# The last stage of a one-core encoder step: the final multiply-add of four of nine row tiles moved to TensorE and ScalarE, and the first tile's combination announced in two halves

## The diff under test

For tiles 0, 2, 4 and 6 the last pass `x * rstd + b` is left to others: ScalarE makes a diagonal of 1/std, TensorE multiplies the tile by it and adds the row of shifts as a product of one row of ones with that row (`scaled`), into `psum[1]`, and ScalarE copies the result to `yc`, from where it is stored. `scaled(t - 3)` stands behind the products of tile t on TensorE; the copy for tile t - 4 stands at the head of ScalarE's step t, before the diagonals of tile t. The first tile's products are announced once for each half of the columns, and VectorE takes it in halves. The extra products behind tiles 0 and 1 are gone. (A semaphore is also saved, by letting the clearing of the zero rows count on another; not shown.)

```diff
@@ -563,6 +564,8 @@
         ya = [view(r_b + D * t, D) for t in range(TILES)]
         yc = [view(r_a + D * t, D) for t in range(TILES)]
         diag = view(r_w + 1024, 2, 2, P)
+        rstd_diag = view(r_w + 1536, P)
+        by_pe = (0, 2, 4, 6)
         x1c = [view(r_m + D * t, D) for t in range(TILES)]
 
 
...
@@ -816,9 +819,12 @@
 
             for t in range(TILES):
                 r = rows_of(t)
-                sp.wait_ge(s_cy, t + 1)
+                if t in by_pe:
+                    sp.wait_ge(s_fy, by_pe.index(t) + 1)
+                else:
+                    sp.wait_ge(s_cy, t + 1 - len([v for v in by_pe if v < t]))
                 dst = y_prompt[0, t * P:t * P + r, :] if t < LAST else y_sample[0]
-                sp.dma_start(dst, ya[t][0:r]).then_inc(s_yo, 16)
+                sp.dma_start(dst, (yc if t in by_pe else ya)[t][0:r]).then_inc(s_yo, 16)
 
             sp.wait_ge(s_yo, 16 * TILES)
             sp.wait_ge(s_ko[0], 16 * 5)
...
@@ -1270,19 +1276,36 @@
                                           stop=f == FC - 1)
                         last.then_inc(s_yp, 1)
 
-            keep_clock(20)
-            for t in range(TILES):
-                r = rows_of(t)
-                pe.wait_ge(s_dg, t + 1)
-                pe.wait_ge(s_y0[t % 4], 32 * (t // 4 + 1))
-                if t >= 2:
-                    pe.wait_ge(s_gated, t - 1)
+            def scaled(v):
+
+                n = by_pe.index(v)
+                pe.wait_ge(s_fd, n + 1)
+                pe.wait_ge(s_cg, v + 1)
+                if n:
+                    pe.wait_ge(s_fy, n)
                 for hh in range(2):
                     cols = slice(hh * 512, hh * 512 + 512)
-                    mm(psum[2 * (t % 2)][0:r, hh, :], diag[0:r, t % 2, 0, 0:r], ya[t][0:r, cols], start=True, stop=False)
-                    last = mm(psum[2 * (t % 2)][0:r, hh, :], diag[0:r, t % 2, 1, 0:r], yc[t][0:r, cols], start=False, stop=True)
-                last.then_inc(s_crs, 1)
-                if t < LAST:
+                    mm(psum[1][:, hh, :], rstd_diag, ya[v][:, cols], start=True, stop=False)
+                    last = mm(psum[1][:, hh, :], cst[0:1, C_CAUSAL:C_CAUSAL + 128], rows8[0:1, 3, cols], start=False, stop=True)
+                last.then_inc(s_fp, 1)
+
+            keep_clock(20)
+            for t in range(TILES + 1):
+                if t < TILES:
+                    r = rows_of(t)
+                    pe.wait_ge(s_dg, t + 1)
+                    pe.wait_ge(s_y0[t % 4], 32 * (t // 4 + 1))
+                    if t >= 2:
+                        pe.wait_ge(s_gated, t - 1)
+                    for hh in range(2):
+                        cols = slice(hh * 512, hh * 512 + 512)
+                        mm(psum[2 * (t % 2)][0:r, hh, :], diag[0:r, t % 2, 0, 0:r], ya[t][0:r, cols], start=True, stop=False)
+                        last = mm(psum[2 * (t % 2)][0:r, hh, :], diag[0:r, t % 2, 1, 0:r], yc[t][0:r, cols], start=False, stop=True)
+                        if hh == 1 or t == 0:
+                            last.then_inc(s_crs, 1)
+                if t - 3 in by_pe:
+                    scaled(t - 3)
+                if 2 <= t < LAST:
                     keep_clock(2)
 
 
...
@@ -1572,9 +1595,12 @@
 
 
             for t in range(TILES + 2):
+                if t - 4 in by_pe:
+                    act.wait_ge(s_fp, by_pe.index(t - 4) + 1)
+                    A(yc[t - 4], psum[1].rearrange("p a c -> p (a c)"), ACT.Copy).then_inc(s_fy, 1)
                 if t < TILES:
                     if t >= 2:
-                        act.wait_ge(s_crs, t - 1)
+                        act.wait_ge(s_crs, t)
                     for i, w in enumerate((w0, w1)):
                         last = A(diag[:, t % 2, i], ident, ACT.Copy, scale=w[:, t:t + 1])
                     last.then_inc(s_dg, 1)
...
@@ -1584,6 +1610,9 @@
                     act.wait_ge(s_cve, v + 1)
                     A(yc[v][0:r], ya[v][0:r], ACT.Square, bias=fin_nm[0:r, v:v + 1],
                       accum_out=fin_sq[0:r, v:v + 1]).then_inc(s_csq, 1)
+                if t - 3 in by_pe:
+                    act.wait_ge(s_cnm, t - 2)
+                    A(rstd_diag, ident, ACT.Copy, scale=ln_rstd[:, t - 3:t - 2]).then_inc(s_fd, 1)
 
 
         @block.vector
...
@@ -2027,8 +2056,14 @@
                 if t < TILES:
                     r = rows_of(t)
                     x = ya[t][0:r]
-                    dve.wait_ge(s_crs, t + 1)
-                    done(TT(x, psum[2 * (t % 2)][0:r].rearrange("p a c -> p (a c)"), rows8[0:r, int(t == LAST)], ALU.mult), s_gated, t + 1)
+                    if t == 0:
+                        dve.wait_ge(s_crs, 1)
+                        TT(x[:, 0:512], psum[0][:, 0], rows8[:, 0, 0:512], ALU.mult)
+                        dve.wait_ge(s_crs, 2)
+                        done(TT(x[:, 512:1024], psum[0][:, 1], rows8[:, 0, 512:1024], ALU.mult), s_gated, 1)
+                    else:
+                        dve.wait_ge(s_crs, t + 2)
+                        done(TT(x, psum[2 * (t % 2)][0:r].rearrange("p a c -> p (a c)"), rows8[0:r, int(t == LAST)], ALU.mult), s_gated, t + 1)
                     done(STT(x, x1c[t][0:r], ALPHA, x, ALU.mult, ALU.add, accum_out=fin_nm[0:r, t:t + 1]), s_cacc, t + 1)
                     done(TS(fin_nm[0:r, t:t + 1], fin_nm[0:r, t:t + 1], -1.0 / D, None, ALU.mult), s_cve, t + 1)
                 v = t - 2
...
@@ -2037,7 +2072,8 @@
                     dve.wait_ge(s_cnm, v + 1)
                     x = ya[v][0:r]
                     done(STT(x, x, fin_nm[0:r, v:v + 1], rows8[0:r, 2], ALU.add, ALU.mult), s_cg, v + 1)
-                    STT(x, x, ln_rstd[0:r, v:v + 1], rows8[0:r, 3], ALU.mult, ALU.add).then_inc(s_cy, 1)
+                    if v not in by_pe:
+                        STT(x, x, ln_rstd[0:r, v:v + 1], rows8[0:r, 3], ALU.mult, ALU.add).then_inc(s_cy, 1)
 
 
         @block.gpsimd
```

More of the change, by code:

```diff
@@ L342, in stream_step @@
         s_hH, s_wH, s_wL = sem("block_h_high"), sem("weights_high"), sem("weights_low")
-        s_gu, s_sg, s_g1, s_a, s_at, s_aH, s_aL, s_yp, s_ye, s_ys = [sem(n) for n in
-            ("gate_up_ready", "gate_sig", "gate_silu", "act_ready", "act_turned", "act_high", "act_low",
+        s_gu, s_sg, s_a, s_at, s_aH, s_aL, s_yp, s_ye, s_ys = [sem(n) for n in
+            ("gate_up_ready", "gate_silu", "act_ready", "act_turned", "act_high", "act_low",
              "down_ready", "y_copied", "y_stored")]
@@ L352, in stream_step @@
         s_dg, s_gated = sem("weights_on_diagonals"), sem("fin_gated")
+        s_fd, s_fp, s_fy = sem("rstd_on_diagonal"), sem("fin_scaled_by_pe"), sem("fin_by_act_ready")
         s_go = sem("queue_order")
@@ L355, in stream_step @@
         s_whg = sem("first_row_gathered")
-        s_boh, s_btok, s_zero = sem("block_onehot"), sem("block_tokens"), sem("zero_rows_ready")
+        s_boh, s_btok = sem("block_onehot"), sem("block_tokens")
         groups = attention_groups()
@@ L796, in _ @@
             sp.wait_ge(s_route, 1)
-            sp.wait_ge(s_zero, 1)
+            sp.wait_ge(s_iota, 5)
             total = sp.value_load(table[0:1, 16:17], min_val=1, max_val=MAX_BLOCKS - 1)
@@ L2141, in _ @@
             pool.wait_ge(s_whg, 16)
-            G.memset(zero_rows, 0.0).then_inc(s_zero, 1)
+            G.memset(zero_rows, 0.0).then_inc(s_iota, 1)
             pool.wait_ge(s_iota, 4)
```

## What the kernel has to compute

```
ffn = hier_moe(h, ...)                                   # sum over two experts of weight * row
x = layer_norm(ALPHA * x + gate * ffn, ln_ffn_g, ln_ffn_b)
# layer_norm(x, g, b) = (x - mean) * rsqrt(var + eps) * g + b
```

## Baseline

| what | value |
|---|---|
| median of three runs | 1382.14 us (1380.56 to 1382.39) |
| the profiled execution's own time | 1381.44 us |
| its span in the profile | 1379.6 us |
| last stage, first product of tile 0 to the end of the span | 1319.36 to 1379.6 us |
| VectorE busy, 1340 to 1360 us | 9.72 of each 10 us |
| TensorE's last product | ends by 1360.5 us |
| ScalarE's square of one tile, and reading out its sum | 1.15 and 0.19 us |
| VectorE's gate, residual, first norm pass, last norm pass | 1.22, 1.24 to 1.28, 1.28, 1.28 us |

### Its profile

How to read it: one execution, slowest core, us unless ns; L and a number is a source line. 1 busy time by engine, 2 the same in 40 slices (tenths; PEclk the granted TensorE clock), 3 DMA queues, 4 the chain that set the end, 5 groups by cost and what they waited for, 6 DMA issues and landing times.

```text
span 1379.6 us, 20025 instructions
## 1 busy us (share of the span) xinstructions
PE 1307.4 (95%) x7293; PEld 1015.5 (74%) x7294; DVE 768.3 (56%) x1040; ACT 544.1 (39%) x750; POOL 318.0 (23%) x449
## 2 busy tenths in 40 slices
PE   4899999999999989999999989999999999999984
PEld 2666678898787756666687877888888888888851
DVE  5734232424502066666699974557888242559648
ACT  0432012332212156556512242457776232357522
POOL 0123320002200066667256521000000000000053
PEclk9999999999999999999999999999999999999997
DMA  9853320102121171211432368867999261649764
GB/s 332 321 183 125 124 69 1 62 1 77 42 66 35 49 215 32 62 32 33 153 108 92 115 244 327 328 236 279 398 399 398 86 240 61 243 158 398 288 222 166
DMA packets 138776, 234.54 MB, mean 170 GB/s; under 512 B 57328, under 2 KB 58936, under 8 KB 138712
## 3 DMA queue, kind: packets, MB, share of 16 engines
q1 hardware_dynamic: 128440, 196.41, 40.3%
q0 software_dynamic: 6496, 23.60, 4.9%
q10 hardware_dynamic: 3776, 13.67, 2.4%
HBM read 197.96 MB, written 35.68 MB: 169 GB/s over the span
## 4 chain that ended last, share of the span: by engine, by line
PE 77%; POOL 7%; DVE 6%; issue 5%; DMA 2%; ACT 1%; SPq 1%; POOLq 0%; ACTq 0%; DVEq 0%
PE psum L834 71%; POOL arena L2101 5%; DMA arena<-in_w_ada_mix 2%; PE psum L1246 2%; PE psum L1061 1%; PE psum L1252 1%; DVE arena L2040 1%; DVE arena L2039 1%; PE psum L941 1%; DVE arena L2032 1%; DVE arena L2031 1%; PE psum L885 1%; PE psum L1155 0%; POOL arena L2098 0%; SPq L656 0%
## 5 line engine op out<-in xcount | busy, mean ns | idle before, releaser
L834 PE MATMUL psum<-arena 128*64 128x128 f32 (+8 forms) x1396 | 168.6, 374 | 25.5 <-DMA arena<-in_w_ada_mix 16.7
L834 PE MATMUL psum<-win_high,x_low 128*128 128x512 f32 (+1 forms) x432 | 168.7, 391 | 0.0
L834 PE MATMUL psum<-win_high,x_high 128*128 128x512 f32 (+1 forms) x416 | 166.3, 400 | 0.0
L834 PE MATMUL psum<-high,h_high 128*128 128x512 f32 x416 | 162.1, 390 | 2.5 <-DVE h_low L1986 2.5
L834 PE MATMUL psum<-win_low,x_high 128*128 128x512 f32 (+1 forms) x416 | 162.5, 391 | 0.0
L834 PE MATMUL psum<-high,h_low 128*128 128x512 f32 x416 | 162.2, 390 | 0.0
L834 PEld LDWEIGHTS psum<-arena 128*64 128x64 f32 (+4 forms) x1396 | 83.8, 144 | 103.5 <-issue 72.7
L1981 DVE TENSOR_TENSOR low_odd<-raw_odd,high 128x2048 fp32r<-128x2048 f32 x48 | 108.0, 2287 | 37.2 <-ACT high L1522 37.1
L1981 DVE TENSOR_TENSOR low_even<-raw_even,high 128x2048 fp32r<-128x2048 f32 x48 | 107.9, 2287 | 37.0 <-ACT high L1522 36.5
L1842 DVE TENSOR_TENSOR_SCAN arena<-arena,psum 128x512 f32<-128x512 f32 (+3 forms) x112 | 108.2, 1004 | 19.7 <-ACT arena L1477 19.5
L2101 POOL TENSOR_TENSOR arena<-arena 128x512 f32<-128x512 f32 (+4 forms) x116 | 96.8, 835 | 9.5 <-POOL arena L2095 0.3
(11 more groups left out here) (258 smaller groups left out, 2381.1 us busy)
## 6 DMA issues: line engine op xcount, KB each, us to landing
raw_even<-in_w_e_gate SPq DMA_DIRECT2D x8, 2048.0 KB, 10.9
raw_even<-in_w_e_up SPq DMA_DIRECT2D x8, 2048.0 KB, 16.8
raw_even<-in_w_e_down SPq DMA_DIRECT2D x8, 2048.0 KB, 15.6
raw_odd<-in_w_e_gate SPq DMA_DIRECT2D x8, 2048.0 KB, 10.6
raw_odd<-in_w_e_up SPq DMA_DIRECT2D x8, 2048.0 KB, 17.0
raw_odd<-in_w_e_down SPq DMA_DIRECT2D x8, 2048.0 KB, 16.0
win<-in_w_in SPq DMA_DIRECT2D x7, 2048.0 KB, 8.4
expert_rows<-arena ACTq DMA_DIRECT2D x26, 512.0 KB, 6.3
```

Of the source, the lines that this page charges most:

```text
L834: pe_last[0] = nc.tensor.matmul(*x, **y)
```

## Timing with the edit

Slower: a run takes 1.0% more time than it did.

The change made the kernel slower: median 1394.62 us of four runs (1392.22 to 1400.04) against 1381.35 us before on the same chip, ratio 1.0102 with a 95% interval of 1.008 to 1.0125. The four spans were 1390.4, 1390.4, 1395.0 and 1398.2 us; the profile shown is the last, of the slowest run (1400.04 us).

The account below looks back on a forecast made before the run. TensorE, held by ScalarE's copy and diagonals, was to bound the stage at 13.0 us a pair; with a serial tail +9.7 us, half clock +3.4, about +13: 1395 us, 1389 to 1399 in 8 of 10 cases.

Parts of the forecast that it names:

- TensorE becomes the bound: From tile 4 on, TensorE's products with ScalarE's copy and diagonals make a pair of tiles 13.0 us, against 10.5 before.
- The one-row products: In each extra group on TensorE, one-row products were taken to cost as much as full ones, 3.43 us a group.
- The tail is serial: After tile 8's products, steps of tile 6, scaled(6), copy, then tile 8's square run serially: 1386.0 against 1376.3, +9.7 us.
- Half clock costs another 3.4 us: At scaled(6), the last group: TensorE idles 4 us before it, so it probably runs at half clock, +3.4 us.
- In all +13: Whole kernel: +9.7 us at the end of the serial tail and +3.4 for half clock, about +13, 1395 us.
- The half signals gain nothing lasting: At the start of the stage, announcing in halves was to bring no lasting gain; no size was given.
- The strongest way to the other side: One-row products and waits nearly free, VectorE bounds, four passes of 1.28 us gone: about 1377 us; 5% for over 0.2% faster.

## Review

### Why the prediction was right

The prediction was 1395 us, slower; measured were 1394.62 us, 1.0102 times the time before (1381.35 us). Its mechanism was right; that the centre was met within 0.4 us is luck, as two terms were too small and one too large. The main cause: for tiles 0, 2, 4 and 6 the last pass became a serial detour through TensorE and ScalarE, longer than the VectorE pass it replaced. Each pass taken from VectorE was worth 1.28 us. In its place stood a group of products of 4.2 us, and, with the order of ScalarE's loop, a copy of 1.0 us and diagonals of 0.6 us for which the next tile had to wait. A pair of tiles went from 10.5 us, set by VectorE, to 13.8 us, set by TensorE. With the tiles left on VectorE and the rest of the change kept, the kernel took 1379.45 us, no different from before within its interval (0.9957 to 1.0007 times); with one tile handed over it took 1387.07 us, and VectorE waited 5.4 us for the next tile.

Point by point:

- **TensorE becomes the bound, and ScalarE's copy ahead of the diagonals holds it.** Right. The chain of waits after the change shows products, copy (1.0 us), diagonals (0.6 us), products. With the copy moved behind the diagonals and the square, the pair fell from 13.8 to 12.9 us.
- **The one-row products, by which the row of shifts is added, cost as much as full ones.** Wrong: a group took 4.2 us where 3.4 were forecast, the 0.8 us by which a pair was under-estimated (13.0 forecast, 13.8 measured). With the shifts added from all 128 rows, the group took 3.5 us. Each change between 128-row and one-row products cost 0.2 us. The Trainium skill, "TensorEngine Tiling (Array Packing)", section Key Properties, says that a change of tiling mode makes TensorE drain. The trace agrees in so far as each change had a cost, 1.05 us for two records instead of 0.86; no row says whether the one-row products were such a change of mode.
- **The tail is serial.** Right: behind tile 8 came 4.1 us of waiting (4 forecast), the last group, the copy, the square, GpSimd and two passes. It was priced too high: from the start of the copy to VectorE's pass over tile 8 the forecast had 4.25 us (1.1, 1.35 and 1.8), and the trace shows 3.1, as GpSimd's steps took 0.8 us and not 1.8. With the copy put last on ScalarE, tile 8's square no longer stood behind the last group.
- **Half clock costs another 3.4 us, as TensorE idles 4 us before the last group.** The kind was right, the size and place less so. In the profiled run the last group ran at 0.50 of the clock and took 8.1 us instead of 4.2, which is 3.9; but the clock had fallen already before tile 8, with TensorE at work, and that cost 3.4 us more. With the copy put last, it went as forecast: the clock was 1.00 through tile 8's products, and behind 4.1 us without a product the last group ran at 0.50 and took 8.1 us. The profiled run was the slowest of four. The runs at 1392.22 and 1392.45 us are near what it would have taken at full clock (1400.0 - 7.3 = 1392.7); they have no profile, so what their clock did in the stage is not shown.
- **In all +13.** The sum forecast was 9.7 us at full clock and 3.4 of half clock. At full clock it should have been 11.7: 9.7, and 3.2 for four groups of 0.8 us more each, less 1.2 in the tail. The clock term was 7.3 us in the profiled run and is not known in the others.
- **The half signals gain nothing lasting.** Right of the halves: VectorE took the first half at 1322.89 us, yet still waited 1.4 us for tile 1. The prediction placed the first tiles without the extra products behind tiles 0 and 1 but gave this no value; with no tile handed over VectorE came to tile 3 1.7 us earlier. In the changed kernel nothing of it is left at the end, behind TensorE's later work.
- **The strongest way to the other side, that VectorE stays the bound (1377 us).** It failed at once: VectorE waited 4.2 us for tile 4.

How much each part weighs: of the 19.0 us by which the profiled stage grew, counted from the end of tile 0's products, 7.3 were the two stretches at half clock. With three edits together (ScalarE's copy put last in its step, the shifts added from all 128 rows, nine extra products to fill TensorE's wait before the last group), 3.9 us over the kernel before were left, and the timed kernel was 1.0036 times as long (1.0016 to 1.0056), with not one wait in 48.8 us of products. That part is TensorE's work itself: 12.1 us a pair against VectorE's 10.5. Of these 12.1 us, 1.7 are extra products that only keep TensorE busy. Without them a pair would take about 10.4 us, an estimate, and TensorE might no longer be the bound; no run tried that, so it stays open whether the hand-over could break even.

What stays open: why the clock falls while TensorE is busy. In the profiles it fell at the end of or within 2.3 us behind four of the ten groups with one-row products that lie ahead of tile 8, and behind none of six with full rows, which is too few to tell. The kernel with the three edits, and so with full rows, showed a mean clock of 0.991 to 0.996 in its ten runs, the changed kernel 0.986 to 0.991 in four. But that kernel also kept TensorE busy before the last group, which by itself raises the mean; two of six runs with full rows alone also had 0.987 and 0.990, and nothing was run that separates these. Moving the copy alone shortened the stage in the profile (tail 72.9 to 64.5 us), but its median, 1396.36 us, does not show it; six runs of this kernel differed by 9 us, and in the profiled one the clock had fallen to 0.93 and 0.86 on average between 775 and 825 us, before the stage.

### What to carry to other kernels

An engine whose last work ends 16 us ahead of the other's (TensorE's here, ahead of VectorE's) is not free at every point: price a hand-over from the place it takes in the chain, as the wait for its input, its own work, and everything its result holds up, not from the spare time in sum. When a helper engine copies out a result nobody waits for, put that copy behind what others wait for in its loop. Ask what rate the receiving engine will have afterwards: here two tiles with one group took 12.1 us at best, more than the 10.5 us that the hand-over was to shorten, and 1.7 of the 12.1 were products made only to keep the engine busy. Count such filler as work as soon as the engine becomes the bound.

### What the runs showed of the hardware

- A change between products of 128 rows and of one row cost TensorE about 0.2 us each way, four times in a group: two records took 1.05 us instead of 0.86, and a group 4.21 us against 3.54 us for the same columns.
- The granted clock fell from 1.00 to 0.50 (2.4 to 1.2 GHz) at about 1368.6 us although TensorE was busy in the microseconds about it (1.00 from 1366 to 1369), 0.5 us behind a group with one-row products; in the kernel with one tile handed over it fell at about 1351.3 us, 0.2 us behind the group, which had itself begun behind 1.8 us without a product. The cause is not shown.
- Behind 4.1 us without a product, the last group ran at 0.50 (8.07 us) in the kernel with the copy put last. With nine extra products in that gap and the shifts added from all 128 rows besides, the clock was 1.00 up to and through the last group (3.7 us). Where nine extra products were the only edit, the clock had already fallen: the nine products themselves took 6.0 instead of 3.9 us before it rose, and the group behind them took 4.2 us at 1.00.
